# A hybrid block on eight cores: attention's first turn opened inside the projection's last fill, with four smaller edits

## The chip, the cores and the metric

One Trainium2 chip, all 8 cores, one program on each core. The metric is the device time in microseconds of the slowest core; a kernel's time is the median of its runs. Each core computes 256 of the 2048 output frames and reads what it needs of the frames before them; the cores exchange nothing.

## The reference, cut to what matters

One layer over 2048 frames of width 1024, in float32. With `a = rmsnorm(x)` and `z = a @ W_in`:

```python
mh = head_layernorm(mlstm_chunkwise(silu(conv4(z_q)), silu(conv4(z_k)), z_v, z_i, z_f)) * sigmoid(z_o)   # 4 heads of 128
ah = softmax(q k^T / 8 + bias[relative distance]) v      # 8 heads of 64; own chunk of 64 frames and the 8 before it
h  = x + concat(mh, ah) @ W_out
h  = h + (gelu(gate) * value) @ W_down,   gate, value = conv3(rmsnorm(h) @ W_up)        # D_FF = 2816
h  = h + (p @ W_ple) * sigmoid(rmsnorm(h) @ W_ple_gate)                                  # p has 256 columns
y  = rmsnorm(h)
```

## The kernel before, in words

Everything is held transposed: channels on the 128 partitions, frames along the free axis. Each float32 matrix product is made of three products of halves, `hi*hi + hi*lo + lo*hi` (`three_products`, L77 to L79): an operand is rounded to fp32r by ScalarE (ACT), and what is left of it is subtracted by VectorE (DVE) or GpSimd (POOL). Weights come in panels of 1024x128 through a ring (`Ring`): SyncE's queue (SP) loads a panel, `round_up` on ACT rounds it in one instruction (L150), `rest` on POOL makes the lower half in two (L157), and TensorE (PE) waits for the lower half at the start of each half of a panel. ACT and POOL run three panels ahead.

The program is three blocks, and between two of them all engines meet.

**`in_projection`.** PE first makes the mLSTM's keys and values for four blocks of 512 frames. In the first block the slices of x (128 channels of 512 frames) and of `w_in` come in turns: SP issues slice k of x and of the key weight, ACT rounds them (`round_x`, `round_wk`), DVE lowers them, and PE multiplies (`first_step`, `first_products`). Slice 0 of the key weight is the one that ACT's own queue loads, whole (`load_w(nc.scalar, 0, ...)`, 256 KB). After that come 20 panels, `N_Q`, `N_A`, `N_K`, `N_V`, `N_O` in groups of four, each filled into one of three PSUM banks (`fill`) and emptied by DVE (`empty`). The last four, `N_O` to `OUT - 1`, are the mLSTM's output gate: DVE empties one, ACT takes the sigmoid, and DVE multiplies a head of `mixed` by it (`let_out`). The gate of the last head is only emptied here, into `last_gate`. The q, k and v of attention go to HBM and come back by heads (`Pairs.load_*`). Beside the last fills the first pair of heads is rounded and lowered for attention: ACT in the step of panel `N_O + 1` (`round_keys`, `round_queries`), DVE in that of `N_O + 2` (`clear_queries`, `lower_queries`, `lower_keys`).

**`attention`.** Four pairs of heads, and five turns for each, 20 in all (`ALL`): two heads times two tiles of 128 queries against 640 keys, and a small one for the two halo queries of both heads. For turn n PE makes the scores (`score`, four matmuls of 320 columns: two halves of the keys, times q_hi and q_lo against a stacked hi and lo key; the halo turn has eight). DVE adds the bias and takes the maximum (`add_bias`, L1790 to L1793). ACT takes the exponential (`exps`, L1736). PE transposes it in five pieces (`turn`, L1647). ACT and DVE copy the two banks out (`first_bank` L1744, `second_bank` L1800), and PE multiplies by the values (`weigh`, L1663). PE's order is score(0), score(1), the first four value tiles (`turn_values`, L1674), and then for each n: score(n + 2), turn(n), weigh(n - 1). turn(n) waits for both copies of n - 1. DVE's order for each n is add_bias(n + 1), a step of the last gate (`let_last_out`), second_bank(n - 1) and then the pair's other work (`values_out` L1811 to L1815, `divide`, `lower`, the halves of `mixed`). The last gate's sigmoid is made here out of exp, +1 at n = 5, a reciprocal over 258 columns at n = 6 (L1851), and the product with the last head at n = 7 (L1854). At n = 13 ACT waits for that product before it rounds the last head.

**`rest_of_block`.** The output projection, the feed-forward part (44 panels up, 24 down) and the embedding's gate (8 panels). The rows p of the embedding are rounded by ACT right after the eighth output panel (`p_hi`, L2087) and lowered by POOL behind the panels of `n == UP + 2` (`p_lo`, L2255, 1 instruction); the first use of both is behind the down projection. At the end DVE makes y tile by tile (`embed_gate`, `embed`), adds the squares of the tile before (`add_last_square`, L2150), squares the last tile (L2236), and PE sums (`last_squares`, L1996 and L1999) and spreads the root (L2030). Then DVE scales y in four operations of two tiles (L2247), and SP stores each, 256 KB, as it is done (L1960).

```python
            for n in range(ALL):                     # attention, PE
                c, m = divmod(n, TURNS)
                if n + 2 < ALL:
                    score(n + 2)
                ...
                turn(n)
                if n:
                    weigh(n - 1)
```

Of the kernel before, what the change touches and what calls it, by code (L numbers as in the profile page):

```python
# [12 lines left out]
fp32r = mybir.dt.float32r  # L13
bf16 = mybir.dt.bfloat16
ALU = mybir.AluOpType
# [4 lines left out]
P = 128  # L20
# [42 lines left out]
FILLS = 3  # L63
# [152 lines left out]
def in_projection(nc, ring, consts, mixed, last_gate, pairs, early, early_hi, x_lo_room, v_room, z_room, xT, columns, w_in, zA, ident, ones, eps):  # L216
# [6 lines left out]
    with ExitStack() as ctx:  # L223
# [59 lines left out]
        pX = pF[:, FILLS]  # L283

# [68 lines left out]
        def load_w(queue, k, first):  # L353
            queue.dma_start(w_raw[:, k], w_in[k * P:(k + 1) * P, first:first + BANK]).then_inc(w_loaded[k], 16)
# [13 lines left out]
        def _(sp):  # L368
# [67 lines left out]
        def _(pe):  # L436
# [137 lines left out]
            def fill(n, i):  # L574
# [14 lines left out]
                last.then_inc(ring.filled, 1)  # L589

# [94 lines left out]
            for n in range(OUT):  # L685
                for i in range(len(fills_of(n))):
# [25 lines left out]
                    if (h := of_head(r, 4)) is not None:  # L712
                        variance(h)

        @block.scalar
        def _(act):
# [15 lines left out]
            def round_wk(k):  # L732
                act.wait_ge(w_loaded[k], 16)
                nc.scalar.activation(wk[0][:, k], w_raw[:, k], ACT.Copy).then_inc(wk_rounded, 1)

            def round_wv(k, g):
                act.wait_ge(w_loaded[k], 32 + 16 * g)
# [110 lines left out]
            load_w(nc.scalar, 0, M_WIDTH)  # L848
# [105 lines left out]
            for n in range(OUT):  # L954
# [27 lines left out]
                if n == N_O + 1:  # L982
                    pairs.round_keys(act, 0, 0)
                    pairs.round_queries(act, 0)
                    pairs.round_keys(act, 0, 1)

        @block.vector
        def _(dve):
# [309 lines left out]
            for n in range(OUT):  # L1298
# [30 lines left out]
                else:  # L1329
# [189 lines left out]
def attention(nc, ring, pairs, mixed, last_gate, gating, mix_hi, mix_lo, xT, h1, h1_loaded, ident):  # L1519
# [14 lines left out]
    with ExitStack() as ctx:  # L1534
# [5 lines left out]
        x = [a.sb(f"x{s}", [P, KEYS]) for s in range(3)]  # L1540
        E = [a.sb(f"E{s}", [P, KEYS]) for s in range(3)]
        ET = [a.sb(f"ET{s}", [P, NB, P]) for s in range(3)]
        most = a.sb("most", [P, 3])
        neg_most = a.sb("neg_most", [P, 3])
        sums = a.sb("sums", [P, 2, TURNS])
        rsum = a.sb("rsum", [P, TURNS])
        heads = a.sb("heads", [P, 2 * TILES, A_DIM])
        with ExitStack() as first:
            pF = Pools(nc, first, "att").ps("begun", [P, BEGUN, BANK])
        pS = [a.ps(f"pS{s}", [P, 2, BANK]) for s in range(2)]  # L1550
        pT = a.ps("pT", [P, 2, BANK // P, P])
# [4 lines left out]
        scored, reduced, biased, exped, turned, first_out, second_out, weighed = a.sems(  # L1556
            "scored reduced biased exped turned first_out second_out weighed")
# [809 lines left out]
```

## Time and profile before

| | us |
|---|---|
| median of 3 runs | 666.14 (665.75 to 669.01) |
| the profiled execution, its own time | 666.04 |
| its slowest core, first to last instruction (core 3) | 664.3 |
| the other cores | 661.6 to 663.4 |
| PE busy on core 3 | 644.7 (97%) |
| DVE, ACT, POOL busy | 364.2, 364.9, 359.0 |

Between the profiled execution's time and the span of its slowest core lie 1.7 us. PE is busy from end to end, so the page's first part says little: what can be won or lost is in the few places where PE stands still or runs at its lower clock. Those are read from the waits of PE, from the order of time around them, and from the windows with the granted clock. A matmul's shown duration is modelled and overlaps the next one; the distance between two starts is its cost.

### The profile page before, as it was taken

What the parts mean: (1) busy time and instruction counts of PE and PEld (TensorE: products, weight loads), DVE (VectorE), ACT (ScalarE), POOL (GpSimd) and SP (SyncE); (2) the same over time, 40 slices, a digit from 0 to 9 for tenths busy, and PEclk for the clock granted to TensorE, in tenths of its full rate; (3) what the DMA queues carried; (4) which work ended last, traced back from release to release, by engine and by line L of the source; (5) the groups of instructions that cost most, each with busy time, mean ns of one, the idle gap of its engine ahead of it and who ended that gap; (6) DMA issues with size and microseconds to landing.
All of it is one profiled execution on the core that took longest, in us unless ns stands there. A gap on an engine that the chain in (4) does not pass through costs nothing. (4 is left out here: it accounts for less than half of the span.)

```text
span 664.3 us, 12052 instructions; the slowest of 8 cores (661.6 to 664.3 us)
## 1 busy us (share of the span) xinstructions
PE 644.7 (97%) x4650; PEld 600.7 (90%) x4650; DVE 364.2 (55%) x755; ACT 364.9 (55%) x643; POOL 359.0 (54%) x304
## 2 busy tenths in 40 slices
PE   7999999999999999999998999999999999999995
PEld 6899799799889998898897888999999999999994
DVE  5566497573443582485516784465566555341364
ACT  5677476555426653242235674658766666545562
POOL 3842325005005494354133551679988889899960
PEclk9999999999999999999998999999999999999997
DMA  6661318100003474238587841665876666577721
GB/s 166 183 174 48 79 36 182 38 1 1 1 1 71 94 155 122 57 89 193 140 245 188 208 136 33 195 171 154 206 194 181 188 186 179 159 197 192 206 58 64
DMA packets 122385, 85.88 MB, mean 129 GB/s; under 512 B 3412, under 2 KB 113876, under 8 KB 121812
## 3 DMA queue, kind: packets, MB, share of 16 engines
q1 hardware_dynamic: 122040, 84.85, 49.6%
q8 instruction: 37, 0.61, 0.4%
q10 hardware_dynamic: 288, 0.27, 0.1%
q14 instruction: 20, 0.16, 0.1%
HBM read 80.12 MB, written 4.98 MB: 128 GB/s over the span
## 5 line engine op out<-in xcount | busy, mean ns | idle before, releaser
L157 POOL TENSOR_TENSOR w_lo<-w_raw,w_hi 128x512 fp32r<-128x512 f32 (+1 forms) x200 | 253.0, 1301 | 111.0 <-ACT w_hi L150 110.9
L150 ACT ACTIVATE w_hi<-w_raw 128x1024 fp32r<-128x1024 f32 (+1 forms) x100 | 103.5, 1036 | 61.9 <-PE inp_pF L79 33.3
L77 PE MATMUL rest_pF<-rest_x_hi,w_hi 128*128 128x258 f32 (+1 forms) x416 | 118.2, 284 | 1.7 <-DVE rest_x_lo L2129 0.7
L79 PE MATMUL rest_pF<-rest_x_hi,w_lo 128*128 128x258 f32 (+1 forms) x416 | 117.2, 282 | 0.0
L78 PE MATMUL rest_pF<-rest_x_lo,w_hi 128*128 128x258 f32 (+1 forms) x416 | 117.1, 282 | 0.0
L77 PEld LDWEIGHTS rest_pF<-rest_x_hi,w_hi 128*128 128x128 f32 x416 | 78.4, 188 | 2.7 <-DVE rest_x_lo L2129 1.1
L78 PEld LDWEIGHTS rest_pF<-rest_x_lo,w_hi 128*128 128x128 f32 x416 | 78.8, 189 | 0.1
L79 PEld LDWEIGHTS rest_pF<-rest_x_hi,w_lo 128*128 128x128 f32 x416 | 78.6, 189 | 0.0
L1347 POOL TENSOR_TENSOR all_mixed<-all_mixed,inp_square 128x512 f32<-128x512 f32 x16 | 23.7, 1480 | 86.3 <-ACT inp_square L730 85.1
L77 PE MATMUL rest_pF<-rest_act_hi,w_hi 128*128 128x256 f32 x176 | 48.6, 276 | 0.0
L78 PE MATMUL rest_pF<-rest_act_lo,w_hi 128*128 128x256 f32 x176 | 48.6, 276 | 0.0
L79 PE MATMUL rest_pF<-rest_act_hi,w_lo 128*128 128x256 f32 x176 | 48.6, 276 | 0.0
L77 PE MATMUL inp_pF<-inp_x_hi,w_hi 128*128 128x258 f32 (+1 forms) x128 | 44.7, 349 | 0.0
L78 PE MATMUL inp_pF<-inp_x_lo,w_hi 128*128 128x258 f32 (+1 forms) x128 | 43.2, 338 | 0.0
L79 PE MATMUL inp_pF<-inp_x_hi,w_lo 128*128 128x258 f32 (+1 forms) x128 | 43.1, 337 | 0.0
L2156 DVE TENSOR_TENSOR rest_pF<-rest_pF,all_x_room 128x258 f32<-128x258 f32 x44 | 19.0, 434 | 43.7 <-PE rest_pF L79 43.6
L1031 DVE SCALAR_TENSOR_TENSOR inp_conv<-all_z_room,all_consts,inp_conv 128x512 f32<-128x512 f32 x36 | 34.4, 956 | 4.9 <-ACT inp_conv L761 4.0
L77 PE MATMUL inp_pF<-w_hi,inp_x_hi 128*128 128x260 f32 x128 | 36.7, 287 | 0.0
L78 PE MATMUL inp_pF<-w_lo,inp_x_hi 128*128 128x260 f32 x128 | 36.3, 283 | 0.0
L79 PE MATMUL inp_pF<-w_hi,inp_x_lo 128*128 128x260 f32 x128 | 36.2, 282 | 0.0
L77 PE MATMUL inp_pF<-inp_x_hi,inp_wk_hi 128*128 128x512 f32 (+1 forms) x96 | 35.7, 372 | 0.0
L790 ACT ACTIVATE all_v_room<-inp_pF,inp_root_col 128x256 f32<-128x256 f32 x29 | 13.6, 469 | 38.1 <-PE inp_pT L571 19.5
(358 smaller groups left out, 1820.7 us busy)
## 6 DMA issues: line engine op xcount, KB each, us to landing
w_raw<-w_ffn_up SPq DMA_DIRECT2D x44, 512.0 KB, 5.0
w_raw<-w_in SPq DMA_DIRECT2D x20, 512.0 KB, 6.6
all_early<-xT SPq DMA_DIRECT2D x32, 256.0 KB, 5.7
w_raw<-w_ffn_down SPq DMA_DIRECT2D x16, 512.0 KB, 4.2
w_raw<-w_out SPq DMA_DIRECT2D x8, 512.0 KB, 9.4
w_raw<-w_ple_gate SPq DMA_DIRECT2D x8, 512.0 KB, 4.8
zA<-inp_stage SPq DMA_DIRECT2D x8, 416.0 KB, 3.7
w_raw<-w_ffn_down SPq DMA_DIRECT2D x8, 384.0 KB, 3.8
```

Source lines behind the costliest of these rows:

```text
L77: nc.tensor.matmul(out, w_hi(k), x_hi(k), start=start and k == 0, stop=False)
L78: nc.tensor.matmul(out, w_hi(k), x_lo(k), start=False, stop=False)
L79: last = nc.tensor.matmul(out, w_lo(k), x_hi(k), start=False, stop=stop and k == kt - 1)
L150: self.nc.scalar.activation(self.slot(0, n)[:, 0:kt, :], self.raw[:, n % RAW, 0:kt, :], ACT.Copy).then_inc(self.upper, 1)
L157: self.nc.gpsimd.tensor_tensor(self.slot(1, n)[:, ks, :], self.raw[:, n % RAW, ks, :], f32(self.slot(0, n)[:, ks, :]), ALU.subtract).then_ ...
L790: nc.scalar.activation(v_tok[:, i, 2 * g:2 * g + 2, 0:M_DIM], source, ACT.Copy, scale=scale)
L1031: nc.vector.scalar_tensor_tensor(out, z_pad[:, h, src + q:src + q + width], consts.taps[:, q, ch:ch + 1], conv_of, ALU.mult, ALU.add).then ...
L1347: nc.gpsimd.tensor_tensor(mean_sq, mean_sq, square[k % 2], ALU.add).then_inc(sq_added, 1)
L2156: nc.vector.tensor_tensor(bank, bank, rstd[:, 0, :], ALU.mult).then_inc(scaled, 1)
```

## The change

1. The scores of attention's turns 0 and 1 are made by PE in the middle of the projection's last fill (`open_attention`, ahead of step 4 of 8 of panel `OUT - 1`), into PSUM banks that attention then reads, and the first four value tiles are transposed after that fill. DVE adds turn 0's bias in the step of `N_O + 2`, ACT takes its exponential after its last gate. Attention starts with score(2) and turn(0).
2. For that the first pair is rounded one panel earlier (ACT at `N_O`), lowered one panel earlier (DVE at `N_O + 1`) but for the second head's keys. PSUM and SBUF places are rearranged: `opening_room` takes the place of `early_hi`, and PSUM tiles are declared in another order.
3. Slice 0 of the key weight is loaded in two halves of its columns: one by ACT's queue, one by SP's, right behind slice 0 of x.
4. The last gate's reciprocal is cut in two halves of 129 columns, at n = 7 and n = 9; the product moves from n = 7 to n = 12.
5. p is rounded by ACT behind unit 6 of the feed-forward part and lowered by POOL at `n == UP + 14`.
6. At the end the square of tile 6 is added ahead of `embed_gate(7)`, and y is scaled and stored in pieces of 2, 3, 2 and 1 tiles.

```diff
@@ in_projection
+        first_banks = [pT[:, n].rearrange("p c t -> p (c t)") for n in range(2)], [pF[:, FILLS - 1], pX]
+        first_scores = pT[:].rearrange("p s c t -> p s (c t)")[:, :, 0:KEYS // 2]
+        opening.values_bank = pG[:].rearrange("p (c t) -> p c t", t=P)
+        opening.second_bank = pF[:, FILLS - 1:FILLS + 1]
...
-        def load_w(queue, k, first):
-            queue.dma_start(w_raw[:, k], w_in[k * P:(k + 1) * P, first:first + BANK]).then_inc(w_loaded[k], 16)
+        def load_w(queue, k, halves):
+
+            for half in halves:
+                at = slice(half * 2 * P, (half + 1) * 2 * P)
+                queue.dma_start(w_raw[:, k, at], w_in[k * P:(k + 1) * P, M_WIDTH + at.start:M_WIDTH + at.stop]).then_inc(w_loaded[k], 16)
...
                 if k:
-                    load_w(sp, k, M_WIDTH)
+                    load_whole_w(sp, k)
+                else:
+                    load_w(sp, k, (1,))
...
                 for k in range(KD):
+                    if n == OUT - 1 and k == KD // 2:
+                        open_attention()
...
+            def open_attention():
+
+                pe.wait_ge(W_done, H * TILES)
+                opening.score(pe, 1, first_banks[0])
+                pe.wait_ge(emptied, FIRST_FILL[OUT - 1])
+                pe.wait_ge(rooted, H)
+                opening.score(pe, 2, first_banks[1])
...
+            pe.wait_ge(hid_done, H)
+            opening.turn_values(pe, opening.values_bank, ident)
...
-            load_w(nc.scalar, 0, M_WIDTH)
+            load_w(nc.scalar, 0, (0,))
...
-                if n == N_O + 1:
+                if n == N_O:
                     pairs.round_keys(act, 0, 0)
                     pairs.round_queries(act, 0)
                     pairs.round_keys(act, 0, 1)
+            opening.exps(act)
...
-                    if n == N_O + 2:
+                    if n == N_O + 1:
                         pairs.clear_queries(nc.vector, 0)
                         pairs.lower_queries(dve, nc.vector, 0)
                         pairs.lower_keys(dve, nc.vector, 0, 0)
+                    if n == N_O + 2:
                         pairs.lower_keys(dve, nc.vector, 0, 1)
+                        opening.add_bias(dve, first_scores)
@@ class Opening
+    def score(self, pe, p, banks):
+
+        pairs, size = self.pairs, KEYS // 2
+        pe.wait_ge(pairs.k_split, 1)
+        pe.wait_ge(pairs.q_split, 1)
+        queries = slice(pairs.HALOS + (p - 1) * P, pairs.HALOS + p * P)
+        for b in range(2):
+            first = CHUNK + (p - 1) * P + b * size
+            keys = pairs.k2[0][:, 0, first:first + size]
+            self.nc.tensor.matmul(banks[b][:, 0:size], pairs.tiles_of(pairs.q_hi[0])[:, 0, queries], keys, start=True, stop=False)
+            last = self.nc.tensor.matmul(banks[b][:, 0:size], pairs.tiles_of(pairs.q_lo[0])[:, 0, queries], keys, start=False, stop=True)
+        last.then_inc(self.scored, 1)
...
+    def add_bias(self, dve, scores):
+
+        both = lambda row: row.rearrange("p (b n) -> p b n", b=2)
+        self.nc.vector.memset(self.sums, 1.0)
+        dve.wait_ge(self.pairs.bias_loaded[0], 16)
+        dve.wait_ge(self.scored, 1)
+        self.nc.vector.tensor_tensor_reduce(both(self.x), scores, both(self.pairs.bias[0][:, 0, 0, :]), 1.0, 3 * NEG, ALU.add, ALU.max,
+                                            self.most[:, 0:1]).then_inc(self.reduced, 1)
...
+    def exps(self, act):
+        act.wait_ge(self.biased, 1)
+        self.nc.scalar.activation(self.E, self.x, ACT.Exp, bias=self.neg_most[:, 0:1], accum_out=self.sums[:, 0, 0:1]).then_inc(self.exped, 1)
@@ attention
-            score(0)
-            score(1)
-            turn_values(0, 0)
...
-                exps(n)
+                if n:
+                    exps(n)
...
-                    act.wait_ge(gated, M_HEADS + 2)
+                    act.wait_ge(gated, M_HEADS + 3)
...
-                if n == GATE_AT + 2:
+                if n in (GATE_AT + 3, GATE_AT + 5):
                     dve.wait_ge(gated, M_HEADS)
-                    nc.vector.reciprocal(last_gate[:], last_gate[:]).then_inc(gated, 1)
-                if n == GATE_AT + 3:
-                    dve.wait_ge(gated, M_HEADS + 1)
+                    half = slice(0, Q // 2) if n == GATE_AT + 3 else slice(Q // 2, Q)
+                    nc.vector.reciprocal(last_gate[:, half], last_gate[:, half]).then_inc(gated, 1)
+                if n == GATE_AT + 8:
+                    dve.wait_ge(gated, M_HEADS + 2)
                     nc.vector.tensor_tensor(mixed[:, M_HEADS - 1, :], mixed[:, M_HEADS - 1, :], last_gate[:], ALU.mult).then_inc(gated, 1)
...
-            nc.vector.memset(sums[:], 1.0)
             pairs.clear_queries(nc.vector, 1)
-            add_bias(0)
             values_out(0, 0)
@@ rest_of_block
-    FREE = 6
-    LAST = 2
+    FREE, FIRST = 6, 2
+    LAST = [(0, 2), (2, 5), (5, 7), (7, 8)]
...
-            nc.scalar.activation(p_hi, p_raw, ACT.Copy).then_inc(p_rounded, 1)
...
+                if j == 2 + PROJ_PIECES:
+                    nc.scalar.activation(p_hi, p_raw, ACT.Copy).then_inc(p_rounded, 1)
...
             for j in range(KD):
+                if j == KD - 1:
+                    add_last_square(j - 1)
                 embed_gate(j)
                 embed(j)
-                if j >= 2:
+                if 2 <= j < KD - 1:
                     add_last_square(j - 1)
...
-                if n == UP + 2:
-                    pool.wait_ge(p_rounded, 1)
+                if n == UP + 2 * (3 + PROJ_PIECES):
+                    pool.wait_ge(p_rounded, PROJ_PIECES + 1)
                     nc.gpsimd.tensor_tensor(p_lo, p_raw, f32(p_hi), ALU.subtract).then_inc(p_split, 1)
```

## Rows read from the trace of the kernel before

**Rows 1.** Busy time by engine (page, first part) and the slowest core's span

```profile
PE 644.7 (97%) x4650; PEld 600.7 (90%) x4650; DVE 364.2 (55%) x755; ACT 364.9 (55%) x643; POOL 359.0 (54%) x304
...
core 3: 664.3 us, clock 0.992
```

**Rows 2.** Who PE waited for: total us, times, longest us

```profile
PE att_pS L1634 <- PEq L223: 1.9, 1, 1.9
PE att_pT L1647 <- DVE att_ET L1800: 1.9, 3, 1.0
...
PE rest_pR L1996 <- DVE rest_sq_sum L2150: 1.7, 1, 1.7
```

**Rows 3.** PE in order of time where attention starts: start, duration, line, count, [idle before]

```profile
353.40 0.58 PE L1634 MATMUL att_pS<-all_early_hi 128*128 128x320 f32 x1 [1.93 <-PEq L223]
...
355.64 1.05 PE L1674 MATMUL att_pX<-all_ident,all_early 128*128 128x128 f32 x4
...
356.95 0.31 PE L1634 MATMUL att_pS<-all_early_hi 128*128 128x320 f32 x1
357.10 0.31 PE L1635 MATMUL att_pS<-all_early_hi 128*128 128x320 f32 x1
...
360.28 0.73 PE L1647 MATMUL att_pT<-all_ident,att_E 128*128 128x128 f32 x5 [0.95 <-DVE att_ET L1800]
```

**Rows 4.** DVE in order of time in the same stretch

```profile
350.16 1.96 DVE L1510 TENSOR_TENSOR all_early_hi<-all_z_room,all_early_hi 64x832 fp32r<-64x832 f32 x2
...
352.50 0.42 DVE L1190 TENSOR_TENSOR all_mixed<-all_mixed,inp_neg_max 128x258 f32<-128x258 f32 x1
...
356.74 0.69 DVE L1811 COPY att_V<-att_pX 128x512 f32<-128x512 f32 x1 [0.78 <-PE att_pX L1674]
...
359.73 0.40 DVE L1800 COPY att_ET<-att_pT 128x256 f32<-128x256 f32 x1
```

**Rows 5.** A window: length, busy (count) of PE, PEld, DVE, ACT, POOL, PEclk, DMA share, GB/s

```profile
354.00:356.00 2.00, 2.00 (x9) 1.96 (x9) 0.99 (x3) 0.50 (x2) 0.00 (x0) 0.50 0.17 28
```

**Rows 6.** Core 2, PE in order of time, its first score and its turn 1

```profile
353.42 0.39 PE L1634 MATMUL att_pS<-all_early_hi 128*128 128x320 f32 x1 [1.93 <-PEq L223]
...
358.88 0.74 PE L1647 MATMUL att_pT<-all_ident,att_E 128*128 128x128 f32 x5 [0.96 <-DVE att_ET L1800]
```

**Rows 7.** Core 3, DVE and PE in order of time, turns 6, 9 and 12

```profile
371.54 1.75 DVE L1851 RECIPROCAL all_last_gate<-all_last_gate 128x258 f32<-128x258 f32 x1
...
381.28 0.42 DVE L1800 COPY att_ET<-att_pT 128x256 f32<-128x256 f32 x1
...
373.72 0.74 PE L1647 MATMUL att_pT<-all_ident,att_E 128*128 128x128 f32 x5 [0.55 <-DVE att_ET L1800]
...
382.11 0.44 PE L1647 MATMUL att_pT<-all_ident,att_E 4*128 4x4 f32 x5
...
390.39 0.74 PE L1647 MATMUL att_pT<-all_ident,att_E 128*128 128x128 f32 x5 [0.40 <-DVE att_ET L1800]
```

**Rows 8.** PE in order of time, in the panels up, where it waits for POOL

```profile
454.41 0.28 PE L78 MATMUL rest_pF<-rest_x_lo,w_hi 128*128 128x258 f32 x1
454.53 0.28 PE L79 MATMUL rest_pF<-rest_x_hi,w_lo 128*128 128x258 f32 x1
455.45 0.36 PE L77 MATMUL rest_pF<-rest_x_hi,w_hi 128*128 128x258 f32 x1 [0.64 <-POOL w_lo L157]
```

**Rows 9.** The chain that ended last, near the end: start, us, what

```profile
655.00 0.42 DVE rest_sq_sum L2150
```

**Rows 10.** The start: ACT's first rounding of a weight, and one issue on SP

```profile
8.20 0.63 ACT L734 ACTIVATE inp_wk_hi<-w_raw 128x512 fp32r<-128x512 f32 x1 [0.48 <-DMA w_raw<-w_in]
...
1.72 0.42 SPq L354 DMA_DIRECT2D w_raw<-w_in  x1
```

**Rows 11.** The last scaling (group of L2247: busy, mean ns) and the stores (us to landing)

```profile
L2247 DVE TENSOR_TENSOR all_early<-all_h,rest_pR 128x512 f32<-128x512 f32 x4 | 2.5, 681 | 1.1 <-PE rest_pR L2030 1.1
...
yT<-all_early SPq DMA_DIRECT2D x4, 256.0 KB, 2.5
```

More of the change, by code:

```diff
@@ L1516, in lower_queries, with __init__, take, turn_values @@
         ops.tensor_tensor(self.halo_places(q_lo), raw[:, :, 0:HALO], f32(self.halo_places(q_hi)), ALU.subtract).then_inc(self.q_split, 1)
-def attention(nc, ring, pairs, mixed, last_gate, gating, mix_hi, mix_lo, xT, h1, h1_loaded, ident):
+class Opening:
+    PAIRS, TURNS = A_HEADS // 2, 2 * (OWN // P) + 1
+    V_FIRST = 4
+    def __init__(self, nc, pools, pairs, room):
+        self.nc, self.pairs = nc, pairs
+        self.room, self.at = room[:, pairs.PARTS:], 0
+        self.x, self.E = self.take(KEYS), self.take(KEYS)
+        self.sums = self.take(2 * self.TURNS).rearrange("p (s n) -> p s n", s=2)
+        self.most, self.neg_most = self.take(3), self.take(3)
+        self.scored, self.reduced, self.biased, self.exped, self.x_turned = pools.sems("scored reduced biased exped x_turned")
+    def take(self, n):
+        self.at += n
+        return self.room[:, self.at - n:self.at]
+    def score(self, pe, p, banks):
[9 more added lines that the diff above has]
+        last.then_inc(self.scored, 1)
+    def turn_values(self, pe, tiles, ident):
+        pe.wait_ge(self.pairs.v_loaded[0], 16)
+        for at in range(self.V_FIRST):
+            last = self.nc.tensor.transpose(tiles[:, at], self.pairs.vT[0][:, CHUNK + at * P:CHUNK + (at + 1) * P], ident[:])
+        last.then_inc(self.x_turned, 1)
+    def add_bias(self, dve, scores):
[5 more added lines that the diff above has]
+                                            self.most[:, 0:1]).then_inc(self.reduced, 1)
+        dve.wait_ge(self.reduced, 1)
+        self.nc.vector.tensor_scalar(self.neg_most[:, 0:1], self.most[:, 0:1], -1.0, None, ALU.mult).then_inc(self.biased, 1)
+    def exps(self, act):
+        act.wait_ge(self.biased, 1)
+        self.nc.scalar.activation(self.E, self.x, ACT.Exp, bias=self.neg_most[:, 0:1], accum_out=self.sums[:, 0, 0:1]).then_inc(self.exped, 1)
@@ L1524, in attention @@
+def attention(nc, ring, pairs, opening, mixed, last_gate, gating, mix_hi, mix_lo, xT, h1, h1_loaded, ident):
     PAIRS, NB = A_HEADS // 2, KEYS // P
@@ L1789, in add_bias @@
                 added = bias[c % 2][:, e, p - 1, :] if p else halo_bias[:, c, :]
-                nc.vector.tensor_tensor_reduce(both(x[s][0:rows, 0:width]), pS[n % 2][0:rows, :, 0:width // 2], both(added),
+                scores = pS[n % 2] if n > 1 else opening.second_bank
+                nc.vector.tensor_tensor_reduce(both(x[s][0:rows, 0:width]), scores[0:rows, :, 0:width // 2], both(added),
                                                1.0, 3 * NEG, ALU.add, ALU.max, most[0:rows, s:s + 1]).then_inc(reduced, 1)
@@ L1956, in _ @@
                 ring.load(sp, n)
-            for c in range(KD // LAST):
+            for c, (first, end) in enumerate(LAST):
                 sp.wait_ge(finished, c + 1)
-                rows = out[c * LAST * P:(c + 1) * LAST * P, :].rearrange("(k p) t -> p k t", p=P)
-                sp.dma_start(rows, y[:, c * LAST:(c + 1) * LAST, :]).then_inc(stored, 16)
-            sp.wait_ge(stored, KD // LAST * 16)
+                rows = out[first * P:end * P, :].rearrange("(k p) t -> p k t", p=P)
+                sp.dma_start(rows, y[:, first:end, :]).then_inc(stored, 16)
+            sp.wait_ge(stored, len(LAST) * 16)
         @block.tensor
@@ L2243, in _ @@
             dve.wait_ge(gained, KD)
-            for c in range(KD // LAST):
-                tiles = slice(c * LAST, (c + 1) * LAST)
-                roots = pR[:, None, 0:OWN].to_broadcast([P, LAST, OWN])
+            for first, end in LAST:
+                tiles = slice(first, end)
+                roots = pR[:, None, 0:OWN].to_broadcast([P, end - first, OWN])
                 nc.vector.tensor_tensor(y[:, tiles, :], h1[:, tiles, own], roots, ALU.mult).then_inc(finished, 1)
@@ L2300, in build_program @@
         early = base.sb("early", [P, KD * BANK])
-        early_hi = base.sb("early_hi", [P, KD * BANK], fp32r)
+        with ExitStack() as first:
+            early_hi = Pools(nc, first, "all").sb("early_hi", [P, KD * BANK], fp32r)
+        opening_room = base.sb("opening_room", [P, KD * BANK])
         z_room = base.sb("z_room", [P, M_HEADS * (PRE + BANK)])
```

55 lines of the change are left out of this document (30 added, 25 removed).

## The prediction

> **What bounds the kernel now.** The busy shares come first: PE is at work for 97% of core 3's 664.3 us, the other engines for 55% [rows 1]. So an edit on another engine pays only where PE stands still, or where PE's clock is low. The waits of PE say where that is [rows 2]: once for the meeting of the engines ahead of attention (1.9 us), three times for DVE's copy inside attention (1.9 us in all), once for the last squares. The order of time around the first of these shows that it costs more than its 1.9 us. PE's last fill ends at 351.47 (353.40 less the 1.93 of idle), its first score starts at 353.40, and turn 1 can be transposed only at 360.28 [rows 3]: 8.81 us. In them PE does two early scores, four value tiles, and then a score, three value tiles, a transpose and another score, about 3.6 us of work at full clock by my estimate (a score is four matmuls at a distance of 0.15 us, [rows 3]). The rest is DVE and ACT filling an empty pipeline, and the clock: in the window from 354 to 356 it is 0.50, that is 1.2 and not 2.4 GHz [rows 5], after PE stood still for 1.93 us.
>
> **The sum, term by term.** It is made against the profiled execution, whose own time is 666.04 us, 0.1 below the median of 666.14.
>
> *Attention's start.* Eight matmuls of 320 columns go into the last fill: 8 x 0.15 = 1.2 us, so it ends at 352.67 instead of 351.47. DVE then empties it and multiplies the third head. In the kernel before DVE ended that at 352.92 (352.50 + 0.42), and only because the two key lowerings from 350.16 (0.98 each) stood ahead [rows 4]. Now one of them is a panel earlier, the other in front of the bias, and DVE starts when the fill is done: the two operations overlap by 0.08 and take 0.77, so DVE ends at about 353.5. PE's four value transposes end at 352.67 plus at most 1.05 (at the low clock, [rows 3]), which is at the latest 353.7 and more likely ahead of DVE. PE's first score stood 0.48 behind DVE's end (352.92 to 353.40); now it stands at about 354.0, 0.6 later. From there the order is shorter. The first thing that DVE needs is the copy of values, which no longer waits for two scores, a bias and the transposes of PE. Before, that copy was at 356.74 and turn 1 of PE at 360.28, 3.54 us later, and between them DVE ran without a pause: copy, bias of turn 1, bias of turn 2, copy of values, second bank at 359.73 [rows 3, 4]. The same row of operations now starts at about 354.0, so turn 1 is at 357.55: **2.7 us** earlier. ACT's exponential of turn 0 with its table load is done beside the last fill, and is worth nothing by itself. Behind turn 1 PE has a pause only in two places (below), so I let this gain pass to the end.
>
> *The last gate.* The reciprocal of 1.75 us stood ahead of the copy for which PE waited 0.55 us at turn 6; its last matmul's distance added, that is about 0.7 us, and it goes [rows 7]. Its second half, 0.9 us, now stands at n = 9 ahead of the copy that started at 381.28 and took 0.42, with turn 9 at 382.11: 0.4 of room, so a new wait of 0.5 us. The product of 0.42 (as at 352.50, [rows 4]) moves to n = 12, ahead of the copy for which PE waited 0.40 at turn 12 already: 0.4 more. In sum **a loss of 0.2 us**. The ends are a gain of 0.7 (both new places hidden, because DVE itself is let off earlier) and a loss of 0.9 (the first gain not had).
>
> *The rows p.* On POOL p_lo stands between two panels, and PE waits behind it: its matmul at 454.53 should have been followed 0.12 later and was followed at 455.45 [rows 8]. That is **0.8 us** gained. In its new place POOL does the same operation in a stretch where PE never waits for it; POOL is busy there most of the time, but three panels ahead. ACT's rounding of p is covered in the same way. If that cover were gone it would cost one operation of about 1.3 us at most.
>
> *The end.* The addition of 0.42 us at 655.00 stands in the chain that ends last, in front of the last square [rows 9]. It moves into DVE's pause ahead of `embed_gate(7)`; the square follows the last addition of y directly and PE has summed the rest by then. **0.4 us** gained.
>
> *The stores.* Scaling still starts at the same point and does the same 2048 columns. The second store is ready half an operation of 0.68 later, 0.35, while the last carries 128 KB less [rows 11]. The four stores carry 1 MB between the end of the first operation and the last landing, 2.5 - 0.7 + 2.5 = 4.3 us, so 128 KB are at most 0.5 us. Between 0.35 lost and 0.5 gained I take 0, as the last issue is where it was and the bytes are the same.
>
> *The first weight.* ACT waited 0.48 us for slice 0 of the key weight [rows 10]. With half of it on another queue it can be there sooner, and ACT, DVE and PE follow one another from there for the next two slices, so it passes on. Against it stands one more issue of 0.42 us on SP in front of all later slices [rows 10]. Between a gain of 0.48 and a loss of 0.42 I take **0.3 us** gained: ACT waits for no slice of x in that stretch, so the late issue has some room.
> The Trainium skill (DMA: Bandwidth & Descriptors, Rules for kernel authors) speaks against this edit: spreading DMAs over the issuing engines does not add bandwidth, since all of them use the same 16 DMA engines, and saves only issue time. By that rule this term would be 0 and the sum 0.3 us smaller; no run here yet shows the same weight loaded both ways.
>
> Sum: 2.7 - 0.2 + 0.8 + 0.4 + 0 + 0.3 = 4.0 us. 666.04 - 4.0 = **662.0 us**, 0.6% less. About 0.5% (3.3 us, so 662.8) is what a measurement of this kernel can tell from no change.
>
> **The rivals.**
> *The clock falls again* (chance 0.20). Core 2 shows what it is worth: the same 1.93 us of waiting ended at 353.42, so its fill ended at 351.49, and turn 1 came at 358.88 [rows 6], 7.39 us later and not 8.81. Its clock stayed high. So 1.4 us of core 3's 8.81 are the clock. In the changed kernel PE still stands about 1.3 us at the meeting and again some 1.5 us ahead of turn 1. If the clock falls there, 2.7 becomes 1.3 and the time 663.4. For it: on core 3 it fell after one pause, and here are two. Against: core 2 escaped with the long pause, and each of the new ones is shorter.
> *The gate finds room* (0.13). DVE's pauses move with PE, both new places are hidden, and the first weight gives its 0.48: the sum is 0.5 + 2.7 + 0.7 + 0.8 + 0.4 = 5.1, 660.9 us.
> *The first weight's queues bring nothing* (0.12). All slices share the same DMA engines, so the halves land when the whole did, or SP's issue holds back what follows: 0 to -0.4 instead of 0.3, that is 662.3 to 662.7. The skill's rule above gives the first of these.
> *PE stands inside the last fill* (0.04). The score waits for the lowered keys and queries. DVE's first key lowering ended at 351.14 (350.16 + 0.98) [rows 4]; one panel earlier, 24 matmuls at 0.12 [rows 8] or 2.9 us, is 348.3. PE comes to the score half a panel before its old end, at about 350.0. So there are 1.7 us of room. If ACT's rounding, and so this lowering, is later than that, PE stands for the difference with the accumulation half done. It must be over 5.7 us late to end slower than before; at 8 us late the time is 668.3. Against it: the keys were in SBUF well before the old rounding.
>
> **How the numbers follow.** The forecast's chance is 0.51, the rivals' 0.20, 0.13, 0.12 and 0.04. The forecast's own range is 661.2 to 662.9, from the bounds of the gate, the stores and the first weight taken together. The range over all cases is 660.6 to 664.4: it reaches down to the case with room and up past the one with the clock by a microsecond, for a loss in the gate on top. Faster by over 0.5% are most of the forecast (0.43), the gate's room (0.13) and half of the case without a gain at the start (0.06): 0.62. Slower by over 0.5% is 0.03, and 0.35 lie within.
>
> **What would show it right or wrong.** In the changed profile: PE's last fill 1.2 us longer with eight matmuls of 320 columns inside and no wait ahead of them; the idle at the meeting 1.3 us or less; about 6.1 us from the old end of the fill to turn 1 (351.47 to 357.55) where 8.81 were; the clock at 1.00 there on most cores; no wait at turn 6, one of about 0.5 at turn 9 and 0.8 at turn 12; no wait for POOL at the panels up, and none new some 35 us later; the sum of squares 0.4 us sooner after the last panel; ACT's first rounding of a weight following its rounding of x by under 0.2 us. I am wrong if PE waits inside the last fill, if the clock falls, or if attention behind turn 1 gives the gain back, that is if its waits for DVE grow beyond 2 us.

## The result and the profile after

The changed kernel takes **668.88 us** (median of 22 runs, 664.64 to 670.47), the kernel before 665.96 beside it: the ratio is 1.0027, with a 95% interval of 1.0017 to 1.0038. It is nearer to that of the means (667.90 and 666.16) than to that of the medians, because the changed kernel's runs fall in two groups (below). The forecast was 662.0 and faster. Medians and ratios are taken from undisturbed runs alone; e13 to e15 met next to none, and the same three kernels ran again as e16 to e18.

What was meant to be gained is there. First, attention's start on core 3, PE's queue (start, duration, engine, line, operation, tiles; in brackets the idle time ahead of it and what ended it):

```profile
351.48 0.28 PE L79 MATMUL inp_pF<-inp_x_hi,w_lo 128*128 128x258 f32 x1
351.60 0.60 PE L1584 MATMUL inp_pG<-all_ident,all_early 128*128 128x128 f32 x4
...
353.04 0.39 PE L1717 MATMUL att_pS<-all_early_hi 128*128 128x320 f32 x1 [0.84 <-PEq L223]
...
356.49 0.74 PE L1730 MATMUL att_pT<-all_ident,att_E 128*128 128x128 f32 x5 [0.95 <-DVE att_ET L1882]
```

The fill ends at 351.76 with eight scores of 0.15 in it, so its old end would be 350.56, and turn 1 comes 5.93 us later; in [rows 3] it was 8.81, and the forecast said 6.1. The clock, 0.50 in [rows 5], is 1.00 here, in the same window of core 3 (PEclk is the third number from the end):

```profile
354.00:356.00 2.00, 1.54 (x12) 1.14 (x9) 1.93 (x9) 1.40 (x4) 1.01 (x2) 1.00 0.37 37
```

The wait for POOL at the panels up [rows 8] is gone, and so is the addition of 0.42 in the chain at the end [rows 9]; the last square now follows the last addition of y directly, and the sum of squares follows the square:

```profile
653.39 0.43 DVE all_early L2273
653.83 0.02 issue
653.85 0.44 DVE all_v_room L2321
654.29 0.04 issue
654.34 0.62 PE rest_pR L2081 x4
```

The loss is in the middle of attention. PE's waits on core 3, the largest group, which was 1.9 in three with 1.0 the longest [rows 2]:

```profile
PE att_pT L1730 <- DVE att_ET L1882: 3.5, 3, 2.1
```

Of the 3.5, 0.95 is the wait at turn 1, as before, and 2.5 are behind it: 0.46 at turn 9 and 2.07 at turn 12, where the product of the last gate now stands. The operations there, first PE's queue, then DVE's, then POOL's, all of core 3:

```profile
377.87 0.41 PE L1730 MATMUL att_pT<-all_ident,all_opening_room 4*128 4x4 f32 x5 [0.46 <-DVE att_ET L1882]
387.79 1.30 PE L1730 MATMUL att_pT<-all_ident,all_opening_room 128*128 128x128 f32 x5 [2.07 <-DVE att_ET L1882]
...
409.45 0.41 PE L1730 MATMUL att_pT<-all_ident,att_E 4*128 4x4 f32 x5 [0.37 <-issue]
```

```profile
382.98 1.73 DVE L1960 TENSOR_TENSOR all_mix_lo<-all_mixed,all_mix_hi 128x258 fp32r<-128x258 f32 x1
...
385.55 1.75 DVE L1938 TENSOR_TENSOR all_mixed<-all_mixed,all_last_gate 128x258 f32<-128x258 f32 x1
387.23 0.41 DVE L1882 COPY att_ET<-att_pT 128x256 f32<-128x256 f32 x1
387.56 0.41 DVE L1960 TENSOR_TENSOR all_mix_lo<-all_mixed,all_mix_hi 128x258 fp32r<-128x258 f32 x1
```

```profile
382.46 1.96 POOL L1541 TENSOR_TENSOR att_second_parts<-all_v_room,att_second_parts 64x832 fp32r<-64x832 f32 x1 [1.37 <-ACT att_second_parts L1530]
385.07 1.95 POOL L1541 TENSOR_TENSOR att_second_parts<-all_v_room,att_second_parts 64x832 fp32r<-64x832 f32 x1 [0.65 <-ACT att_second_parts L1530]
```

Turn 9 waits 0.46, as forecast (0.5). But the product takes **1.75 us and not 0.42**. It begins 0.48 behind a key lowering of POOL and ends at 387.30, 0.28 behind that lowering's end (387.02). The lowering of `mixed` at 382.98 does the same: it ends 0.29 behind POOL's operation. The same operation takes 0.41 at 387.56, where POOL is idle. The copy for PE stands behind the product, PE waits 2.07 us, and then this happens (windows of core 3):

```profile
386.00:388.00 2.00, 0.21 (x1) 0.25 (x2) 2.00 (x4) 0.59 (x2) 1.02 (x1) 0.91 0.03 8
388.00:390.00 2.00, 2.00 (x11) 2.00 (x11) 1.21 (x4) 0.49 (x1) 0.00 (x0) 0.50 0.00 0
390.00:392.00 2.00, 2.00 (x11) 1.86 (x11) 0.00 (x0) 0.04 (x1) 0.00 (x0) 0.50 0.03 8
392.00:394.00 2.00, 2.00 (x11) 1.96 (x10) 1.31 (x5) 1.96 (x6) 0.20 (x1) 0.50 0.00 0
394.00:396.00 2.00, 2.00 (x18) 2.00 (x17) 1.97 (x5) 1.98 (x5) 2.00 (x2) 0.88 0.00 0
```

PE is busy for 0.21 of 2.00 us, the clock goes to 0.50 (1.2 instead of 2.4 GHz), and for six microseconds PE does 11 instructions in 2 us where the last row has 18. How long this lasts differs from core to core. From 384 to 400 the clock is 0.79 on five cores, 0.89 on two, 1.00 on core 6. The stretch from the start of turn 1's transposes to that of turn 19's (356.49 and 409.45 above) sorts the cores in the same way, and it is the quantity to compare kernels by, since it does not depend on when a core began:

| kernel | turn 1 to turn 19, us | PEclk 384 to 400 |
|---|---|---|
| before | 48.92 to 48.96 on all eight | 1.00 on all |
| changed | 50.12 on core 6; 51.4 on two; 53.0 on five | 1.00; 0.89; 0.79 |

So the pauses cost 1.2 us on core 6 (50.12 less 48.93), and with the low clock it is another 1.3 us on two cores and 2.9 on five. It can be more in other runs. In the 22 runs the slowest core has a mean clock of 0.991 in six (664.6 to 666.3 us), and of 0.983 to 0.986 in the other sixteen (666.8 to 670.5). The mean over the eight cores' spans is 662.5 us over these runs, and it was 662.6 for the kernel before: the average core gained as much as it lost. The time is that of the slowest core, and this is the one on which the clock was low longest.

The row that should have been read ahead of the prediction is in the trace of before, on DVE and on POOL of core 3:

```profile
387.25 1.72 DVE L1878 TENSOR_TENSOR all_mix_lo<-all_mixed,all_mix_hi 128x258 fp32r<-128x258 f32 x1
```

```profile
386.73 1.95 POOL L1510 TENSOR_TENSOR att_second_parts<-all_v_room,att_second_parts 64x832 fp32r<-64x832 f32 x1 [1.78 <-ACT att_second_parts L1499]
```

An operation of the very shape of the product, one turn from its new place, took 1.72 us beside the same POOL operation. The Trainium skill states it as a rule (SBUF — State Buffer, Who interferes with whom): a DVE instruction with two inputs in SBUF shares a read port with a GpSimd instruction that reads SBUF, by an exclusive lock, while a DVE instruction with at most one SBUF input, outside the modes that take both ports, does not contend. The rows of this case agree: the two operations above end 0.28 and 0.29 us behind POOL's, and the reciprocal of e4 below, with one SBUF input, is not stretched.

### The profile page after: what moved, and what is told of

Its sections match the earlier page's. It is cut to its first block and busy times, and to the rows that moved or that the text cites. A ratio compares the mean times of both kernels' runs of the same rounds, so it can differ in the third digit from the quotient of the medians.

```text
span 664.5 us, 12056 instructions; the slowest of 8 cores (659.8 to 664.5 us)
## 1 busy us (share of the span) xinstructions
PE 646.3 (97%) x4650; PEld 603.6 (91%) x4650; DVE 366.2 (55%) x756; ACT 365.0 (55%) x643; POOL 358.6 (54%) x304
```

## The experiments

Each was timed in five rounds beside the kernel before. "n" is attention's turn.

**e1: the gate back in its early places**, everything else as changed.

```
-                if n in (GATE_AT + 3, GATE_AT + 5):      # halves of the reciprocal, n = 7 and 9
-                if n == GATE_AT + 8:                     # product, n = 12
+                if n == GATE_AT + 2:                     # whole reciprocal, n = 6
+                if n == GATE_AT + 3:                     # product, n = 7
```

> The changed kernel with the last gate's places as before the change (whole reciprocal at n = 6, product at n = 7). Theory (the product at n = 12 stretched from 0.42 to 1.75 us beside POOL's lowering, and the 2.07 us pause of PE at turn 12 it makes, cost the time directly and by the clock behind it): the product takes 0.42 again, no wait over 1 us at turn 12, clock 1.00 from 388 to 394, and 661.5 to 663.5 us, a ratio to the kernel before of 0.993 to 0.997. Rival (the earlier start or the new order makes the clock fall wherever attention is, whatever the gate does): a half-clock stretch of 3.4 us or more stays in attention on most cores, and the time is 666 or more.

Measured: 662.27 us, ratio 0.9944 (0.9932 to 0.9956). The longest wait of attention is 1.0 again, the clock from 384 to 400 is 1.00 on all cores, turn 1 to turn 19 takes 48.94 to 48.98. The theory holds: the gate's late places cost 6.6 us (668.88 less 662.27). Without it the forecast's other terms, 4.2 us, would give 661.8, and 662.27 is 0.4 above that.

**e2: the gate's late places alone**, in the kernel before.

```
-                if n == GATE_AT + 2:
-                if n == GATE_AT + 3:
+                if n in (GATE_AT + 3, GATE_AT + 5):
+                if n == GATE_AT + 8:
```

> The kernel before with only the last gate's places of the change. Theory: the pause at turn 12 of about 2 us and one more half-clock stretch behind it come on top of the one at attention's start: 668 to 671 us, ratio 1.003 to 1.008. Rival (the gate's places are harmless without the earlier start, because POOL and DVE then meet elsewhere): 665.5 to 666.5, ratio 0.999 to 1.001.

Measured: 669.42 us, ratio 1.0059 (1.0044 to 1.0075); the wait at turn 12 is 2.06 to 2.08. The places do their harm without the earlier start. The same wait did not lower the clock everywhere: cores 2, 3 and 6 kept 1.00 from 384 to 400.

**e3: the gate clear of POOL and in DVE's pauses**, everything else as changed.

```
+            def let_last_out_late(n):
+                if n == GATE_AT + 4:                      # second half of the reciprocal, n = 8
+                    nc.vector.reciprocal(last_gate[:, Q // 2:Q], last_gate[:, Q // 2:Q]).then_inc(gated, 1)
+                if n == GATE_AT + 6:                      # product, n = 10
...
                 if n:
                     second_bank(n - 1)
+                let_last_out_late(n)                      # behind the copy
```

> The changed kernel with the reciprocal's second half in DVE's pause at n = 8 (behind its copy of the second bank) and the product at n = 10 behind the copy, where POOL has just ended its panel. Theory: the waits at turns 6, 9 and 12 are all under 0.3 us, the product takes 0.42, no stretch at half clock from 386 to 396, and 660.5 to 662.5 us, ratio 0.991 to 0.996, some 0.5 to 1 us under the version with the early places. Rival (a half-clock stretch comes anyway): 665 or more.

Measured: 661.41 us, ratio 0.9930 (0.9917 to 0.9944); once more as e17. No wait at turns 6 and 9, one of 0.40 to 0.41 left at turn 12 on seven cores, clock 1.00 on all. DVE on core 3:

```profile
378.60 0.41 DVE L1941 TENSOR_TENSOR all_mixed<-all_mixed,all_last_gate 128x258 f32<-128x258 f32 x1
...
382.53 1.72 DVE L1964 TENSOR_TENSOR all_mix_lo<-all_mixed,all_mix_hi 128x258 fp32r<-128x258 f32 x1
```

The product takes 0.41 where it begins while POOL stands still (POOL's next operation starts at 378.87); the lowering of `mixed`, which was not moved, still meets POOL. The expected wait of under 0.3 at turn 12 was therefore missed by 0.1.

**e4: the pause without POOL.** e3, and at n = 12 a reciprocal of 258 columns, its result unused.

```
+                if n == GATE_AT + 8:
+                    dve.wait_ge(gated, M_HEADS + 3)
+                    nc.vector.reciprocal(last_gate[:], last_gate[:])
```

> The version with clear places, and at n = 12, where the change had its product, one more reciprocal of 258 columns on last_gate after its last use (result unused), 1.75 us of DVE that POOL cannot stretch. Theory (what costs is PE's pause, whatever makes it): PE waits about 2 us at turn 12 and the clock goes to 0.50 behind it, 665.5 to 669 us, 3 us or more above the version without it. Rival (the clock's fall has another cause than the pause, and the pause costs only itself): no stretch at half clock there, at most 1.7 us above the version without it.

Measured: 668.29 us, ratio 1.0034 (1.0022 to 1.0047), 6.9 more than e3. DVE's reciprocal and, behind the copy, PE's turn 12 on core 3, then core 1's clock:

```profile
385.62 1.76 DVE L1934 RECIPROCAL all_last_gate<-all_last_gate 128x258 f32<-128x258 f32 x1
```

```profile
387.80 1.19 PE L1730 MATMUL att_pT<-all_ident,all_opening_room 128*128 128x128 f32 x5 [2.01 <-DVE att_ET L1882]
```

```profile
384.00:400.00 16.00, 13.99 (x82) 12.87 (x81) 11.99 (x28) 8.57 (x20) 6.12 (x4) 0.69 0.25 67
```

The reciprocal has one input in SBUF and takes the same 1.76 as the 1.75 of [rows 7], although it runs beside POOL's lowering. It is the pause that costs, whatever makes it. Turn 1 to turn 19 takes 49.56 on the core with the clock at 1.00, 50.9 on two, 52.4 to 52.5 on three, and 55.6 on two, with clocks of 0.89, 0.79 and 0.66 to 0.69. So the step from 0.89 to 0.79 costs 1.6 us and the longest stay at the low clock 6.0 (55.6 less 49.6). The mean clock over the span of those last two cores is 0.984, the one that the slowest core had in most runs of the changed kernel. The core at 1.00, core 2, did not have this pause: there PE waited for ACT one turn earlier, and only 0.19 us for DVE at turn 12.

```profile
383.62 0.74 PE L1730 MATMUL att_pT<-all_ident,att_E 128*128 128x128 f32 x5 [1.63 <-ACT att_E L1816]
...
386.66 0.74 PE L1730 MATMUL att_pT<-all_ident,all_opening_room 128*128 128x128 f32 x5 [0.19 <-DVE att_ET L1882]
```

So the clock fell on all seven cores that paused 2.01 us, and not on the one that paused 1.63.

**e5: POOL away.** The changed kernel with the product at n = 12, and POOL's last two key lowerings cut to 16 of 832 columns. This leaves out most of the lower half of those keys.

```
+        cols = slice(0, 16) if c == A_HEADS // 2 - 1 else slice(None)
```

> The changed kernel as it is, product at n = 12, but POOL's two lowerings of the last pair's keys cut to 16 of 832 columns (this leaves out part of the computation: those two heads use keys without their lower part). Theory (the product is stretched by POOL's operation beside it, not by its place): the product takes 0.42 us, the lowering of mixed at n = 11 also 0.42 instead of 1.73, PE's wait at turn 12 is 0.9 us or less, no half-clock stretch, 661 to 663 us. Rival (the product is slow at n = 12 for another reason, such as its two operands or a semaphore): 1.7 us still, 666 or more.

Measured: 660.84 us, ratio 0.9928 (0.9915 to 0.9942). DVE on core 3:

```profile
384.06 0.41 DVE L1961 TENSOR_TENSOR all_mix_lo<-all_mixed,all_mix_hi 128x258 fp32r<-128x258 f32 x1
...
385.31 0.42 DVE L1939 TENSOR_TENSOR all_mixed<-all_mixed,all_last_gate 128x258 f32<-128x258 f32 x1
```

Same place, same operation, 0.42 instead of 1.75, and no wait at turn 12 at all. The edit also frees the lowering one turn earlier (0.41 for 1.73), but in e3 that one is still 1.72 and PE waits only 0.4, so it is the product that makes the long pause. With e4 this closes the chain: POOL's operation beside it stretches the product, the product makes the pause, and the pause lowers the clock.

**e6: half the pause.** e4 with a reciprocal of 129 columns.

```
-                    nc.vector.reciprocal(last_gate[:], last_gate[:])
+                    nc.vector.reciprocal(last_gate[:, 0:Q // 2], last_gate[:, 0:Q // 2])
```

> The version with clear places and one more reciprocal of 129 columns (0.95 us) on last_gate after its last use, at n = 12. It halves the added work of the 258 columns. Theory (the clock falls only behind a pause of PE of about 2 us as before the change at the meeting): PE waits some 0.8 to 1.0 us at turn 12, the clock stays 1.00, 661.5 to 663 us, under 1 us above the version without it. Rival (any pause of that size at this place, where PE has just been through several, lowers the clock): half-clock stretches on some cores and 664 or more.

Measured: 662.13 us, ratio 0.9943 (0.9930 to 0.9957), 0.7 more than e3; PE on core 3:

```profile
386.70 0.74 PE L1730 MATMUL att_pT<-all_ident,all_opening_room 128*128 128x128 f32 x5 [1.21 <-DVE att_ET L1882]
```

The wait was 1.21 on seven cores (expected 0.8 to 1.0) and absent on core 6, and the clock stayed at 1.00 on all eight. 0.8 us less of pause saved 6.2 us.

**e7 and e8: the parts that were not the gate.** e7 is the kernel before with attention's opening alone, e8 the kernel before with rows p, the last squares, the stores and the first weight, without the opening.

> The kernel before with only attention's opening (scores in the last fill, bias and exponential of turn 0 there, the value transposes ahead, bank layout); gate, rows p, end and first weight as before. Forecast's term: 2.7 us earlier at turn 1, and with the clock not falling at the meeting up to 1.4 more on the slowest core: 662.5 to 663.6 us, ratio 0.995 to 0.9965. Rival (attention behind the opening gives it back, DVE being late at the next turns): 665 or more.

> The kernel before with rows p, the order of the last squares, the pieces of the stores and the first weight's two queues as in the change; attention's start and the gate as before. Forecast's terms 0.8 + 0.4 + 0 + 0.3 = 1.5: 664.2 to 664.9 us, ratio 0.9975 to 0.9985. Rival (the first weight or the stores give nothing or cost): 665 or more.

Measured: e7 664.03 us, ratio 0.9978 (0.9969 to 0.9988), e8 664.14, ratio 0.9972 (0.9962 to 0.9983), beside 665.73 for the kernel before. The opening brings 1.7 us by the medians (1.5 by the ratio), less than the 2.7 of the forecast, and e7 stands 0.4 us above the range that was expected of it; the rest brings 1.6 (1.9 by the ratio), for 1.5. Together that is 3.3 us, where e1 has 3.7 (665.96 less 662.27); the intervals, some 0.7 us to either side, cover the difference.

**e9: DVE's lowerings of `mixed` later**, at n = 13 and 14, two each.

```
-                if c == PAIRS - 2 and 0 < m <= M_HEADS:   # one each at n = 11, 12, 13, 14
+                for h in {3: (0, 1), 4: (2, 3)}.get(m, ()) if c == PAIRS - 2 else ():
```

> The version with clear places, and DVE's four lowerings of mixed at n = 13 and 14 (two each), when POOL has done its lowerings of keys, instead of n = 11 to 14. Theory (a DVE operation with two operands in SBUF is held until POOL's operation beside it ends): all four take 0.42 us, where those of n = 11 and 12 took 1.72 and 1.42, and the wait of 0.41 at turn 12 goes: 0.3 to 0.5 us less than the version with clear places. Rival (the DVE load now at n = 13, 14 makes a wait of the same size there): no difference.

Measured: 662.20 us, ratio 0.9949 (0.9934 to 0.9964): 0.8 more than e3 where 0.3 to 0.5 less was expected. The wait at turn 12 is gone, but DVE and POOL of core 3 show the old collision in a new place:

```profile
388.52 0.77 DVE L1963 TENSOR_TENSOR all_mix_lo<-all_mixed,all_mix_hi 128x258 fp32r<-128x258 f32 x2
...
390.61 1.68 DVE L1963 TENSOR_TENSOR all_mix_lo<-all_mixed,all_mix_hi 128x258 fp32r<-128x258 f32 x2
```

```profile
389.02 2.65 POOL L157 TENSOR_TENSOR w_lo<-w_raw,w_hi 128x512 fp32r<-128x512 f32 x2 [2.69 <-ACT w_hi L150]
```

Two lowerings take 0.77 without POOL and 1.68 beside its weight panel. PE waits 0.45 at turn 14, and more behind it, as a window of core 3 shows, and on three of eight cores the clock is 0.89 from 384 to 400:

```profile
390.00:394.00 4.00, 3.11 (x23) 2.69 (x22) 3.93 (x13) 1.61 (x5) 1.67 (x2) 0.87 0.28 83
```

So a low clock needs no single pause of 2 us. DVE and POOL do the same on all eight cores here, and turn 1 to turn 19 takes 49.8 to 49.9 us on those three and 48.5 on the others: 1.4 us for the clock alone.

**e16 and e17: the lowerings clear of POOL, and e3 again.** e16 has heads 0 and 1 at n = 13 ahead of the attention heads' lowering, in DVE's pause, head 2 behind it, head 3 at n = 15.

```
+                if n == 13:
+                    for h in (0, 1):
+                        lower_mixed(h)                   # the lowering of one head, as before
                 if c and m == 3:
                     lower(c - 1)
+                if n in (13, 15):
+                    lower_mixed(2 if n == 13 else 3)
```

> The version with clear places, with DVE's lowerings of mixed where POOL stands still: heads 0 and 1 at n = 13 ahead of the lowering of the attention heads, head 2 behind it, head 3 at n = 15. Theory (DVE's two-operand operation is held by POOL's beside it): all four take 0.42, no wait of 0.4 us at turns 12 and 14, no half-clock stretch on any core, 0.3 to 0.5 us less than the version with clear places of this call. Rival (freed DVE time changes nothing, as PE waits a turn later for another reason, ACT or the values): within 0.2 us of it or above it.

> The version with clear places again, for the comparison inside this call: 661.0 to 661.9 us, no half-clock stretch in attention on any core.

Measured: e16 **660.27 us, ratio 0.9918** (0.9906 to 0.9930), e17 661.00, ratio 0.9927 (0.9912 to 0.9942). DVE of e16, core 3:

```profile
386.68 0.76 DVE L1929 TENSOR_TENSOR all_mix_lo<-all_mixed,all_mix_hi 128x258 fp32r<-128x258 f32 x2
...
388.94 0.43 DVE L1929 TENSOR_TENSOR all_mix_lo<-all_mixed,all_mix_hi 128x258 fp32r<-128x258 f32 x1
...
393.56 0.41 DVE L1929 TENSOR_TENSOR all_mix_lo<-all_mixed,all_mix_hi 128x258 fp32r<-128x258 f32 x1
```

All four take about 0.4, no wait for DVE is left behind turn 1, the clock is 1.00 on all cores, and turn 1 to turn 19 takes 47.36 where e17 has 47.96. e16 is the best version of the study, 0.8% under the kernel before and 8.6 us under the changed one; against e17 the two intervals overlap, and the 0.6 us in the trace are the firmer number.

**e10, e11, e12, e18: e3 with one part each as before the change**: the first weight's slice 0 whole on one queue, the rows p, the four equal stores, the order of the last squares.

```
e10 -                    load_w(sp, k, (1,))               # and (0,) on ACT's queue
    +            load_w(nc.scalar, 0, M_WIDTH)             # whole
e11 +            nc.scalar.activation(p_hi, p_raw, ACT.Copy).then_inc(p_rounded, 1)   # ahead of the panels up
e12 -    LAST = [(0, 2), (2, 5), (5, 7), (7, 8)]
    +    LAST = 2
e18 -                if j == KD - 1:
    -                    add_last_square(j - 1)            # ahead of embed_gate(7)
```

> The version with clear places, with the first weight's slice 0 loaded whole on ACT's queue as before the change. By the forecast's term: ACT waits for it again and the time is 0.3 us longer, 661.6 to 662.2. Rival (the halves land when the whole did): no difference.

> The version with clear places, with the rows p rounded and lowered in their old places (ACT ahead of the panels up, POOL between two panels). By the forecast's term: PE waits about 0.65 us for POOL at the panels up, on every core, and the time is 0.8 us longer, 662.0 to 662.7. Rival (PE gets that pause elsewhere, at the panels 35 us later, in the new place): under 0.3 us.

> The version with clear places, with the output scaled and stored in four equal pieces of two tiles. By the forecast's term (0, between 0.35 lost and 0.5 gained): within 0.3 us of the version with clear places. Rival (the smaller last piece lands sooner by its share): 0.3 to 0.5 us longer.

> The version with clear places, with the addition of the last but one square behind embed(7) as before the change. By the forecast's term: the addition of 0.42 us is back in the chain that ends last, 0.4 us more than the version with clear places of this call. Rival (the square waits for something else there): no difference.

| part taken back | median, us | more than 661.17 | in the trace, mean of eight cores | forecast |
|---|---|---|---|---|
| e10 first weight | 661.79 | 0.6 | the projection's last fill ends at 352.6, in e3 and e17 at 351.7 | 0.3 |
| e11 rows p | 662.41 | 1.2 | turn 19 to the last matmul of the panels 244.2, not 243.2 | 0.8 |
| e12 stores | 661.35 | 0.2 | - | 0 |
| e18 last squares | 661.69 | 0.5 | last panel's matmul to the sum of the last square 2.40, not 1.98 | 0.4 |

661.17 is the median of e3 and e17, the same kernel, together. The intervals of these four overlap that of e3, so each alone rests on its rows more than on its time. In e11 the wait is back on PE, here on core 3:

```profile
PE rest_pF L77 <- POOL w_lo L157: 0.6, 1, 0.6
```

In e10 ACT waits for the weight again on all eight cores, by 0.52 to 1.53 us. In the four kernels that load it whole this wait is 1.0 in the mean of all cores (0.43 to 1.91), in the thirteen with two queues 0.15 (none on 62 of 104 cores, 0.88 at most). PE keeps most of that: less 1.2 us where the scores are inside, the last fill ends at 351.15 to 351.51 in the four and at 350.44 to 350.90 in the thirteen, 0.7 us earlier in the mean. This bears on the rule against the edit. The Trainium skill (DMA: Bandwidth & Descriptors, Rules for kernel authors) says that issuing from several engines adds no bandwidth. The halves landed sooner all the same, so a first transfer's arrival was not set by bandwidth alone here; whether issue or the order behind it did this, no run tells. The time of e10 alone would not exclude the 0 that the rule gives; the rows do.

## Why the prediction was wrong

**The step that failed is the last gate**, and in it one term: the product "of 0.42 (as at 352.50)" at n = 12. Its duration was taken from a place where POOL was not reading, and carried to a place where it is. It took 1.75. With that the forecast's own rule gives the pause: 0.40 already there, 1.75 in front, and 2.07 measured. Pauses alone made attention 1.2 us longer (core 6), where the gate's term said 0.2: 1.0 is the mis-sized operation. The rest of the loss is the low clock that followed, which the term did not have at all.

**The rival of the clock was right in kind and wrong in place.** It stood at the meeting, where the clock in fact stays at 1.00 on all cores, and it was worth 1.4 us once. It fell at turn 12, behind a pause of the size that had lowered it at attention's start before [rows 3, 5], and cost 1.3 and 2.9 us on the cores of the trace, and up to 6 in e4. The prediction wrote down the sign to look for, waits for DVE of over 2 us behind turn 1 (2.5 measured), but no rival had a price for it. As the rival on the slower side it had a wait inside the last fill, at 0.04; PE did not wait there.

**The start** came as worked out, 5.93 us from the old end of the fill to turn 1 for 6.1, with the first score 1.28 behind the fill's end (1.3). Its worth was too high, 2.7 for 1.7 (e7), for a reason of its own: the 8.81 of core 3 has 1.4 us of low clock in it, as the first rival says, and the forecast counted them as gained on the core that decides. From the fill's old end to turn 1 it was 7.38 to 8.81 on the eight cores before, 8.16 in the mean, and 5.93 on all of them in e7, so on a core whose clock stayed up the opening brings 1.45 us. **Turn 6 and turn 9** went as forecast.

**Rows p** (0.8; e11 1.2, in the rows 1.0), **the end** (0.4; e18 0.5, in the rows 0.4) and **the stores** (0; e12 0.2) hold. In their new place the rows p make no wait. **The first weight** was worth more than its 0.3: 0.6 in e10, 0.7 in the rows.

So the sum of the other terms was 3.7 us instead of 4.2, and the gate's was +6.6 instead of +0.2 (668.88 less 662.27). The range up to 664.4 did not hold it, since its bound for the product was one where POOL does nothing.

## What to carry to other kernels

Price an operation by the row of its kind that has the same company on the other engines, not by the one that is nearest in the code; a DVE operation with two inputs in SBUF begun beside a POOL operation lasted here until 0.3 us behind POOL's end. Before moving work off one wait, list what the other engines do at the new place, and add up the pause there: here 1.2 us cost at most itself, and 2.0 us cost itself and, on most cores, 1.3 to 6 us of low clock behind it; but e9 lost the clock with shorter waits in a row. On eight cores the slowest decides, so a loss that strikes cores unevenly weighs more than its mean, which did not move here at all.

## What the hardware showed unexpectedly

- **A pause of the same length lowers the clock on some cores and not on others.** At turn 12, 2.0 us did so on seven of eight cores in the changed kernel, on all seven that had it in e4, on five of eight in e2. At attention's start 1.93 us did so on six of eight cores in the kernel before, on five in e8, on two in e2, with the same code there. 1.2 us did so on none of seven (e6). In e9 waits of under 0.5 us each did it on three. What decides on a core, no run tells.
- **How long it then stays low is spread too**: 51.4 and 53.0 us in the changed kernel, and 50.9, 52.5 and 55.6 in e4, each for the same work.
- **DVE's two-input operation ends just behind POOL's, however early it began**: 0.27 to 0.30 us behind it in all 243 cases of the traces in attention, begun 0.5, 0.8 or 1.25 us after POOL's in most of them, which gives some 1.73, 1.42 and 1.55 us for an operation of 0.42. POOL's operation, begun first, is not longer for it, 1.95 with DVE's behind it and 1.96 beside a reciprocal.
- **Between two of POOL's operations either can be first.** The lowering of `mixed` at n = 14 comes up as the first of POOL's two for a weight panel ends. In the changed kernel it takes 0.42 on core 6 and POOL's two 2.79; on the other seven it takes 1.54 to 1.56 and POOL's two 2.50 to 2.52. Core 3, then core 6:

```profile
395.05 1.55 DVE L1960 TENSOR_TENSOR all_mix_lo<-all_mixed,all_mix_hi 128x258 fp32r<-128x258 f32 x1
...
393.66 0.42 DVE L1960 TENSOR_TENSOR all_mix_lo<-all_mixed,all_mix_hi 128x258 fp32r<-128x258 f32 x1
```

  In e2 two cores with the clock at 1.00 differ by this: 50.83 us from turn 1 to turn 19 with the long lowering, 50.12 with the short one. So of the 1.3 and 2.9 us of the low clock in the changed kernel up to 0.7 could be this; e9, where the lowerings are alike on all cores, has 1.4 for the clock alone.
